# Hybrid mLSTM/Conformer trunk: where the blocks of the convolution's layer norm stand among the projection's column pieces

## What was changed

Two tables of places are changed, nothing else. With the pieces counted from `S_B`, the blocks of the first pass stood at 71, 72, 74, 75, 77, 78, 80, 81 and now stand at 71, 73, 75, ..., 85. The `var` sums stood after 83, 86 and 87 and now stand after 86, 87 and 88. The blocks of the second pass stood at 88, 89, 91, 92, 94, 96, 97, 99 and now stand at 91, 92, 93, 94, 95, 97, 98, 99. The reloads of the second pass follow: blocks 0 and 1 are loaded two slots ahead of block 0's place, blocks 2 to 4 two slots behind it, and blocks 5 to 7 at piece 95, as before.

```diff
@@ -122,7 +122,7 @@
 SUM_AFTER = {S_B + 66: ("mu", 0), S_B + 67: ("mu", 1), S_B + 70: ("mu", 2),
-             S_B + 83: ("var", 0), S_B + 86: ("var", 1), S_B + 87: ("var", 2)}
+             S_B + 86: ("var", 0), S_B + 87: ("var", 1), S_B + 88: ("var", 2)}
@@ -221,8 +221,8 @@
-PASS1 = {FULL[S_B + 71 + 3 * k // 2]: k for k in range(KB)}
-PASS2 = {FULL[S_B + at]: k for k, at in enumerate((88, 89, 91, 92, 94, 96, 97, 99))}
+PASS1 = {FULL[S_B + 71 + 2 * k]: k for k in range(KB)}
+PASS2 = {FULL[S_B + at]: k for k, at in enumerate((91, 92, 93, 94, 95, 97, 98, 99))}
```

## The program it belongs to

```python
proj = xn @ p['w_in']                      # q, k, v, o, i, f, u, gates
...
h, C, n, m = mlstm(q, k, v, ig, lf, C, n, m)
...
glu = u[..., :D_B] * jax.nn.sigmoid(u[..., D_B:])
c, conv_buf = causal_dwconv(glu, conv_buf, p['conv_dw'], p['conv_b'])
c = jax.nn.silu(layernorm(c, p['conv_ln_g'], p['conv_ln_b']))
yb = c @ p['w_proj_b'] + p['b_proj_b']
```

## The kernel as it stood

| what | value |
|---|---|
| time, median of three | 1934.39 us |
| the profiled execution's own time | 1933.08 us |
| its span | 1931.2 us |
| TensorE busy (matmul) | 1905.2 us, 99% |
| VectorE busy | 1295.2 us, 67% |
| ScalarE busy | 832.2 us, 43% |
| first pass: subtractions start | 713.7 to 779.9 us |
| the `var` matmuls | 792.5 to 816.5 us |
| second pass: scalings start | 823.8 to 879.7 us |
| load of a block in the first pass, issue to landing (least, median, most, with its stores) | 2.8, 5.7, 8.9 us |
| load of a block in the second pass, issue to landing | 3.9, 7.1, 10.1 us |

### Profiler output for the unedited kernel

The page is one execution under the profiler, slowest core; times in us unless marked ns, Lnnn a source line. Parts: engine busy times, 40 slices in busy tenths (PEclk is TensorE's granted clock), DMA queues, the critical chain, the costliest instruction groups (busy, mean ns, idle before and its releaser), DMA issues.

```text
span 1931.2 us, 32359 instructions
## 1 busy us (share of the span) xinstructions
PE 1905.2 (99%) x13095; PEld 1881.5 (97%) x13095; DVE 1295.2 (67%) x1991; ACT 832.2 (43%) x1534; POOL 69.5 (4%) x122
## 2 busy tenths in 40 slices
PE   9999999999999999999999999999999999999997
PEld 8999999999999999899999999999999999999997
DVE  7798989696777735354444468977677677646363
ACT  5454444423333334463122345654445444545342
POOL 0000000011111111110000000000000000000000
PEclk9999999999999999999999999999999999999998
DMA  3323222444343347658231313212122122556554
GB/s 133 129 82 130 101 97 86 159 121 101 85 123 95 96 114 215 178 179 311 94 137 44 129 53 126 87 71 79 69 89 79 68 88 91 201 189 216 205 175 153
DMA packets 108675, 240.24 MB, mean 124 GB/s; under 512 B 19052, under 2 KB 58732, under 8 KB 108528
## 3 DMA queue, kind: packets, MB, share of 16 engines
q1 hardware_dynamic: 99600, 205.66, 31.0%
q0 software_dynamic: 8928, 32.51, 7.4%
HBM read 182.20 MB, written 55.94 MB: 123 GB/s over the span
## 4 chain that ended last, share of the span: by engine, by line
PE 91%; DVE 4%; DMA 2%; ACT 1%; issue 1%; SPq 0%; POOL 0%; DVEq 0%; ACTq 0%; POOLq 0%
PE ps L1069 12%; PE ps L1070 12%; PE ps L1071 12%; PE ps L1428 7%; PE ps L1426 7%; PE ps L1427 7%; PE ps L1226 4%; PE ps L1227 4%; PE ps L1228 4%; PE ps L1444 4%; PE ps L1445 4%; PE ps L1446 4%; PE ps L1158 2%; PE ps L1155 1%; PE ps L1138 1%
## 5 line engine op out<-in xcount | busy, mean ns | idle before, releaser
L1069 PE MATMUL ps<-rx,fhi 128*128 128x364 f32 (+2 forms) x1120 | 376.1, 336 | 3.0 <-DMA flo<-wts 2.4
L1070 PE MATMUL ps<-rx,fhi 128*128 128x364 f32 (+2 forms) x1120 | 364.8, 326 | 0.0
L1071 PE MATMUL ps<-rx,flo 128*128 128x364 f32 (+2 forms) x1120 | 364.6, 326 | 0.0
L1069 PEld LDWEIGHTS ps<-rx,fhi 128*128 128x128 f32 x1120 | 211.3, 189 | 5.3 <-issue 2.9
L1070 PEld LDWEIGHTS ps<-rx,fhi 128*128 128x128 f32 x1120 | 211.3, 189 | 1.5
L1071 PEld LDWEIGHTS ps<-rx,flo 128*128 128x128 f32 x1120 | 211.1, 188 | 0.0
L1444 PE MATMUL ps<-ghi,dhi 128*128 128x384 f32 (+1 forms) x528 | 173.2, 328 | 2.7 <-DVE glo L2723 2.3
L1445 PE MATMUL ps<-glo,dhi 128*128 128x384 f32 (+1 forms) x528 | 172.3, 326 | 0.0
L1446 PE MATMUL ps<-ghi,dlo 128*128 128x384 f32 (+1 forms) x528 | 172.2, 326 | 0.0
L2716 DVE TENSOR_TENSOR dlo<-draw,dhi 128x1408 fp32r<-128x1408 f32 x48 | 77.7, 1624 | 118.7 <-ACT dhi L1975 118.6
L1590 ACT ACTIVATE qkv<-ps 128x364 f32<-128x364 f32 (+1 forms) x72 | 34.0, 473 | 202.2 <-PE ps L1071 202.1
(11 more groups left out here) (345 smaller groups left out, 5330.1 us busy)
## 6 DMA issues: line engine op xcount, KB each, us to landing
draw<-wdn SPq DMA_DIRECT2D x48, 704.0 KB, 4.2
uraw<-wts SPq DMA_DIRECT2D x44, 512.0 KB, 4.3
fhi<-wts POOLq DMA_DIRECT2D x31, 512.0 KB, 7.0
flo<-wts POOLq DMA_DIRECT2D x31, 512.0 KB, 6.2
fraw<-wts SPq DMA_DIRECT2D x27, 512.0 KB, 3.6
araw<-wts SPq DMA_DIRECT2D x52, 256.0 KB, 2.6
scr_g<-cva SPq DMA_DIRECT2D x22, 512.0 KB, 2.6
graw<-scr_g SPq DMA_DIRECT2D x43, 192.0 KB, 4.1
```

Of the source, the lines that this page charges most:

```text
L1069: pe.matmul(b, hi[:, w], src[:, his[k], cols], start=(k == 0), stop=False)
L1070: pe.matmul(b, hi[:, w], src[:, los[k], cols], start=False, stop=False)
L1071: mm = pe.matmul(b, lo[:, w], src[:, his[k], cols], start=False, stop=(k == KB - 1))
```

## A guess before measuring

The prediction took TensorE to bound the kernel, through its waits between pieces 71 and 101 and its clock. Its terms, -6.5 + 2.9 + 1.5 = -2.1 us, gave 1932.3 us, with a range from 1928.8 to 1936.3 us.

## Timing with the edit

About level: a run takes 0.43% more time than it did.

The kernel after takes 1939.25 us (median of nine runs, 1937.23 to 1940.68); the kernel before, timed beside it, 1930.70 us (nine runs, 1925.79 to 1935.28). The ratio is 1.0043, 95% interval 1.0029 to 1.0057: slower by 0.43%, outside the predicted range. The profiled executions have spans of 1931.2 and 1936.9 us.

What follows compares the result with a forecast made beforehand.

Steps and rivals of the forecast that it cites:

- First pass: Blocks four pieces apart on one buffer: the 4.0 us wait behind a reload and 2.5 us of lower clock go, -6.5 us.
- The wait at the first var matmul: At piece 86, TensorE waits for VectorE's scores and then the last square's sum: +2.9 us, with no fall of the clock.
- Second pass: Pieces 91 to 95: five blocks in a row leave ScalarE and VectorE about full, a late eviction delays TensorE: +1.5 us, estimated.
- A late reload of block 2 as its turn comes: In the second pass, block 2's reload is issued just as its turn comes; part of the same 1.5 us.
- The strongest way to the other side: ScalarE's backlog at pieces 93 to 99 (5 us, not 1.5) and lower clock at var matmul (2.5 us): 1938.3 us.

## Looking back

### Why the prediction was wrong

The main cause of the 0.43% is the second pass: its blocks stand one per piece, and the two engines that work on them pass each block back and forth in 6.1 us while TensorE does a piece in 4.0. ScalarE empties TensorE's PSUM banks from the same queue, so TensorE waited 7.6 us in six waits for its late evictions, restarted six times, and found its clock lowered at the end; from the last step to the next stage it took 54.0 us instead of 46.7. Moving the second pass alone made the kernel 7.0 us slower than the kernel before, and with one change of order on VectorE, the scaling of a block ahead of the split of an earlier one, the changed kernel fell by 9.1 us to 1930.11 us.

Step by step:

- **First pass, foretold -6.5 us** (blocks further apart, so that no reload is late: no wait of 4.0 us and no lower clock behind it). Right in mechanism, and in size against the profiled execution of the kernel before. With the var sums moved out of the way too, the stretch from the first to the last step took 393.6 us against 400.0 before, 6.4 us less, and no wait for a reload is left. But the forecast hung this gain on three times of the kernel before that were all high (median 1934.39 us). Of 29 later runs of it 10 lie between 1924.6 and 1928.0 us and 19 between 1930.5 and 1935.6, while the kernels that have the wider first pass spread less: the changed kernel by 3.5 us, its three variants by at most 1.7 us each. With the old first pass and only the second pass moved, eight runs spread by 6.5 us, two of them (1933.65 and 1934.24 us) apart from the other six (1937.44 to 1940.13). A reload that is late in some executions and not in others would make such a picture. That is argued from the times alone: no low run of the kernel before was profiled. If it is so, the gain against a low run is smaller than 6.4 us.
- **The wait at the first var matmul, foretold +2.9 us** (VectorE adds the last square only behind the step's scores of the same piece). The wait was foreseen, and 3.1 us were measured. The clock was judged wrongly: that it would not fall, as it had not fallen behind a wait of 2.4 us, did not hold. With the lower clock and the restart the place cost 4.7 us: with the var sums one piece later the stretch from the first to the last step took 393.6 us instead of 398.3, and the kernel 1933.70 us. This is a second term that was too small, by 1.8 us.
- **Second pass, foretold +1.5 us.** This is the step that failed: it cost 7.3 us. The 1.5 us was an estimate with no sum behind it. The forecast called ScalarE and VectorE "about full" and so reckoned with throughput: ScalarE's work per block and piece (tanh 1.3, gain 1.3, rounding 1.1, an eviction 0.45) is 4.15 us against 4.0, which would make a small backlog. What counted was the latency of the loop through both engines: rounding, split, scaling, tanh, gain, 6.1 us in all. It closes only because VectorE's program has the split of block j ahead of the scaling of block j+2. With that order turned round, and the same work, ScalarE did a block in 3.87 us, and the stretch from the last step to the next stage took 44.7 us instead of 54.0.
- **A late reload of block 2 as its turn comes,** named for the same 1.5 us. It played no part: in the changed kernel no operation of the second pass waited for a transfer in this stretch. It showed only once VectorE scaled ahead of the split, as one idle time of 1.01 us of VectorE.
- **The strongest way to the other side** (backlog of ScalarE through pieces 93 to 99, and the clock falling behind the var matmul, 1938.3 us) named both places of the loss and came near the measured 1939.25 us, and was given too little weight. Its cause for the second pass was again too much work on ScalarE, which the reordered kernel rules out, and its 5 us there were 7.3; the total came near in part because it started from 1934.39 us, a high median of three, where nine runs gave 1930.70.

The sum from the measured terms, against the profiled kernel before: -6.4 + 4.7 + 7.3 = +5.6 us, the difference of the two spans. Against the median of the kernel before it is 8.6 us, and that further 3 us is not explained in a trace; executions without a late reload, as supposed above, would give it.

On the loop the Trainium skill bears as well: PSUM — Partial Sum Buffer, section "Engine vs sequencer instructions", has the queues of ScalarE and VectorE as strictly first in, first out. The trace agrees: in the changed kernel VectorE sat idle 2.49 us until ScalarE's rounding ended at 863.5 us, did the split, and only then the scaling that stood behind it in its program:

```profile
863.56 1.29 DVE L2475 TENSOR_TENSOR rz<-fz,rz 128x1088 fp32r<-128x1088 f32 x1 [2.49 <-ACT rz L1781]
864.77 1.29 DVE L2483 TENSOR_TENSOR fz<-fz,stat 128x1088 f32<-128x1088 f32 x1
```

### What to carry to other kernels

Where two engines pass blocks to and fro, add up one round trip through both in their program order, not each engine's work alone; the spacing of the blocks (here 4.0 us) has to be larger than that round trip (here 6.1 us), or the order has to be turned so that what the other engine needs next comes first. Move a consumer only as far as leaves its producer one slot ahead on every engine between them: here a sum of squares that was finished in the same piece after which its matmul stands cost 4.7 us. Take the base of a forecast from more than three times: here three gave 1934.39 us, nine 1930.70 and 29 others 1931.84, these in two groups about 7 us apart.

### What the runs showed of the hardware

The length of a wait did not tell whether the clock falls. TensorE's granted clock was at the lower of its two levels (1.2 GHz; the upper is 2.4) behind a wait of 4.0 us in the kernel before, and behind waits of 3.1 us and, at 890.01 us, 1.93 us in the kernel after. It stayed at the upper level behind 2.4 us in the kernel before, and behind the waits of 1.92 and 1.94 us that end at 863.94 and 870.13 us in the kernel after.

In the second pass the place of the fall moved from kernel to kernel. With the second pass alone moved, the clock fell behind a wait of 1.92 us that ends at 864.69 us (0.67 granted from 864 to 868 us), with the var sums one piece later behind 1.92 us at 860.12 (0.68 from 860 to 864 us). With the changed kernel's second pass begun one piece earlier it fell behind 1.84 us, and the trace shows no other wait of TensorE in the 50 us before that one:

```profile
859.59 0.43 PE L1069 MATMUL ps<-rx,fhi 128*128 128x364 f32 x1 [1.84 <-ACT spl L1603]
```

```profile
860.00:864.00 4.00, 4.00 (x17) 4.00 (x16) 2.91 (x3) 2.22 (x2) 0.00 (x0) 0.57 1.01 402
```

So several short waits are not needed for it, and a single one of 2.4 us need not bring it. What decides is not shown here. The stretch at the lower level cost about 1.5 us in the kernel after. The Trainium skill, TensorE: Matmul & The Clock Gate, section "HAM oscillation — how this bites in real kernels", tells of gaps between groups of matmuls after which the next group starts at the lower clock; the trace agrees in that each fall named here stands behind a wait.

The first matmul after a wait took 0.43 us in the chain where the next ones add 0.17; six such restarts, 0.26 us each, were 1.6 us of the second pass's loss, and the view of waits doesn't count them.
